# mLSTM outputs of a core's own queries: the state of the first six key tiles plus the scores of the last two, in place of scores over all eight tiles

### What does this kernel compute?

```python
    def step(carry, blk):
        C, n, m = carry
        qb, kb, vb, ib, fb = blk
        F = jnp.cumsum(fb, axis=1)
        a = ib - F
        m_t = F + jnp.maximum(m[:, None, :], lax.cummax(a, axis=1))
        logD = jnp.where(causal, F[:, :, None, :] + a[:, None, :, :] - m_t[:, :, None, :], -jnp.inf)
        s = jnp.einsum('bthd,bshd->btsh', qb, kb) * jnp.exp(logD)
        inter = jnp.exp(F + m[:, None, :] - m_t)
        num = jnp.einsum('btsh,bshv->bthv', s, vb) + inter[..., None] * jnp.einsum('bhvd,bthd->bthv', C, qb)
        den = jnp.sum(s, axis=2) + inter * jnp.einsum('bhd,bthd->bth', n, qb)
        h = num / jnp.maximum(jnp.abs(den), jnp.exp(-m_t))[..., None]
        m_end = m_t[:, -1]
        F_end = F[:, -1]
        w_end = jnp.exp(F_end[:, None, :] + a - m_end[:, None, :])
        decay = jnp.exp(F_end + m - m_end)
        C_new = decay[..., None, None] * C + jnp.einsum('bsh,bshv,bshd->bhvd', w_end, vb, kb)
        n_new = decay[..., None] * n + jnp.einsum('bsh,bshd->bhd', w_end, kb)
        return (C_new, n_new, m_end), h

    blocks = (to_chunks(q), to_chunks(k), to_chunks(v), to_chunks(i_raw), to_chunks(logf))
    (C, n, m), hs = lax.scan(step, (C0, n0, m0), blocks)
    return jnp.moveaxis(hs, 0, 1).reshape(B, T, H, Dh), C, n, m

def mlstm_branch(mq, mk, mv, mo, mif, b_if, g_norm, C0, n0, m0):
```

### What does the change do?

The mLSTM scores, their decay factors and the values are computed for the last two key tiles only. What the first six tiles give a query comes from their state: the keys' weights for these six are taken relative to the maximum after tile six (one more column of m_rows, broadcast with bc), the state sum is cut in two groups (six tiles and two tiles, in one PSUM bank), ScalarE copies the first to c_past, and the values start with a product of c_past and the queries scaled by inter_q. The denominator and the prompt's final state are completed on VectorE (memory_sum). mlstm_values moves from ahead of diff_max_all to behind the second fill, and mlstm_out from ahead of diff_sum to behind it. Buffers shrink from eight tiles to two.

```diff
--- before.py
+++ after.py
@@ -27,6 +27,7 @@
 HALO = CONV_W - 1
 
 FREE_TILES = NKT - 1 - -(-HALO // P)
+NEAR = NKT - FREE_TILES
 
 PARTS = ((0, 3), (3, FREE_TILES), (FREE_TILES, NKT))
 
@@ -216,7 +217,8 @@
     eps = sb("eps", [P, 1])
     a_col = sb("a_col", [P, NKT, H])
     a_cols = sb("a_cols", [DEC_T, H])
-    m_rows = sb("m_rows", [H, 2, OWN])
+    m_all = sb("m_rows", [H, 2, OWN + 1])
+    m_rows = m_all[:, :, 0:OWN]
     kv_s = sb("kv_s", [P, KV_TILES, DEC_T])
     lam = sb("lam", [P, 6])
     idx = sb("idx", [P, NPG], I32)
...
@@ -276,8 +278,12 @@
     hm = at_region(late, "hm", [P, H, OWN])
     hd = at_region(late, "hd", [P, H, OWN])
     sq_b = at_region(late, "sq_b", [P, H, OWN])
-    dec_w = at_region(late, "dec_w", [P, NKT, NQ])
-    p_m = at_region(late, "p_m", [P, NKT, NQ])
+    dec_w = at_region(late, "dec_w", [P, NEAR, NQ])
+    p_m = at_region(late, "p_m", [P, NEAR, NQ])
+    m_past = at_region(late, "m_past", [P, H])
+    inter_q = at_region(late, "inter_q", [P, H, NQ])
+    q_int = at_region(late, "q_int", [P, NQ])
+    c_past = at_region(late, "c_past", [P, DH + 1])
     s_t = at_region(late, "s_t", [P, NKT, 2, NQ])
     mx = at_region(late, "mx", [P, 2, NQ])
     wk = at_region(late, "wk", [P, NKT, DH])
...
@@ -877,7 +882,7 @@
                 product("bc", h)
                 if reused("bc", h):
                     pe.wait_ge(*freed("bc", h))
-                pe.matmul(bank("bc", h)[:, 0:2 * OWN], sel_row[:, h, :], m_rows[:].rearrange("r a t -> r (a t)"),
+                pe.matmul(bank("bc", h)[:, 0:2 * OWN + 1], sel_row[:, h, :], m_all[:].rearrange("r a t -> r (a t)")[:, 0:2 * OWN + 1],
                                  start=True, stop=True).then_inc(*T.step("bc", h))
             own_chunk("dq", 0)
             own_chunk("dq", 1)
@@ -892,27 +897,28 @@
 
             def mlstm_scores(h):
                 pe.wait_ge(*A.after("own", "mq", h // 2))
-                for i, (t0, t1) in enumerate(PARTS):
-                    product("ms", h, i)
-                    if reused("ms", h, i):
-                        pe.wait_ge(*freed("ms", h, i))
-                    out = bank("ms", h, i)
-                    for t in range(t0, t1):
-                        mm = pe.matmul(out[:, (t - t0) * NQ:(t - t0 + 1) * NQ], kt_m[:, h, t * P:(t + 1) * P],
-                                       q_m[:, h, Q0:OWN], start=True, stop=True)
-                    if i == 2:
-                        mm = pe.matmul(out[0:DEC_T, 2 * NQ:2 * NQ + DEC_T], kv_s[:, Z_MK + h, :], q_m[:, h, S0:DEC_T],
-                                       start=True, stop=True)
-                    mm.then_inc(*T.step("ms", h, i))
+                product("ms", h)
+                if reused("ms", h):
+                    pe.wait_ge(*freed("ms", h))
+                out = bank("ms", h)
+                for t in range(NEAR):
+                    pe.matmul(out[:, t * NQ:(t + 1) * NQ], kt_m[:, h, (FREE_TILES + t) * P:(FREE_TILES + t + 1) * P],
+                              q_m[:, h, Q0:OWN], start=True, stop=True)
+                pe.matmul(out[0:DEC_T, NEAR * NQ:NEAR * NQ + DEC_T], kv_s[:, Z_MK + h, :], q_m[:, h, S0:DEC_T],
+                          start=True, stop=True).then_inc(*T.step("ms", h))
 
             def mlstm_values(h):
 
                 pe.wait_ge(*V.after("p_m", h))
+                pe.wait_ge(*V.after("q_int", h))
+                pe.wait_ge(*A.after("c_past", h))
                 product("mnum", h)
                 if reused("mnum", h):
                     pe.wait_ge(*freed("mnum", h))
-                for t in range(NKT):
-                    mm = pe.matmul(bank("mnum", h)[:, Q0:OWN], v_m[:, t, h, 0:DH], p_m[:, t, :], start=(t == 0), stop=(t == NKT - 1))
+                out = bank("mnum", h)[:, Q0:OWN]
+                pe.matmul(out, c_past[:, 0:DH], q_int[:], start=True, stop=False)
+                for t in range(NEAR):
+                    mm = pe.matmul(out, v_m[:, FREE_TILES + t, h, 0:DH], p_m[:, t, :], start=False, stop=(t == NEAR - 1))
                 mm.then_inc(*T.step("mnum", h))
                 product("mden", h)
                 if reused("mden", h):
@@ -964,8 +970,10 @@
                 if reused("C", h):
                     pe.wait_ge(*freed("C", h))
                 out = bank("C", h)
-                for t in range(NKT):
-                    mm = pe.matmul(out[:, 0:DH + 1], wk[:, t, :], v_m[:, t, h, :], start=(t == 0), stop=(t == NKT - 1))
+                for t in range(FREE_TILES):
+                    pe.matmul(out[:, 0:DH + 1], wk[:, t, :], v_m[:, t, h, :], start=(t == 0), stop=(t == FREE_TILES - 1))
+                for t in range(FREE_TILES, NKT):
+                    mm = pe.matmul(out[:, 2 * DH:3 * DH + 1], wk[:, t, :], v_m[:, t, h, :], start=(t == FREE_TILES), stop=(t == NKT - 1))
                 mm.then_inc(*T.step("C", h))
 
             def sample_state(h):
@@ -1116,7 +1124,6 @@
                 diff_max(h)
                 state_of(h)
                 turn_rows("gate1", h)
-                mlstm_values(h)
                 diff_max_all(h)
                 if last:
                     memory_rows()
@@ -1124,6 +1131,7 @@
                 state_sum(h)
                 (sample_keys, sample_scores, sample_turn, memory_join)[h]()
                 fill()
+                mlstm_values(h)
                 if last:
                     value_sums(h)
                     exp_sums(h)
@@ -1425,11 +1433,15 @@
             for h in range(H):
                 act.wait_ge(*T.after("bc", h))
                 out = bank("bc", h)
-                act.activation(neg_m[:, h, :], out[:, 0:OWN], ACT.Copy, scale=-1.0).then_inc(*A.step("neg_m", h))
-                act.activation(exp_m[:, h, :], out[:, OWN:2 * OWN], ACT.Exp, scale=-1.0).then_inc(*A.step("bc", h))
+                act.activation(neg_m[:, h, :], out[:, 0:OWN + 1], ACT.Copy, scale=-1.0).then_inc(*A.step("neg_m", h))
+                act.activation(m_past[:, h:h + 1], out[:, OWN:OWN + 1], ACT.Copy).then_inc(*A.step("m_past", h))
+                act.activation(exp_m[:, h, :], out[:, OWN + 1:2 * OWN + 1], ACT.Exp, scale=-1.0).then_inc(*A.step("bc", h))
             for h in range(H):
                 act.wait_ge(*A.after("neg_m", h))
-                act.activation(w_col[:, :, h], a_col[:, :, h], ACT.Exp, bias=neg_m[:, h, OWN - 1:OWN]).then_inc(*A.step("w_col", h))
+                act.wait_ge(*A.after("m_past", h))
+                act.activation(inter_q[:, h, :], neg_m[:, h, Q0:OWN], ACT.Exp, bias=m_past[:, h:h + 1]).then_inc(*A.step("inter_q", h))
+                act.activation(w_col[:, 0:FREE_TILES, h], a_col[:, 0:FREE_TILES, h], ACT.Exp, bias=neg_m[:, h, OWN:OWN + 1]).then_inc(*A.step("w_past", h))
+                act.activation(w_col[:, FREE_TILES:NKT, h], a_col[:, FREE_TILES:NKT, h], ACT.Exp, bias=neg_m[:, h, OWN - 1:OWN]).then_inc(*A.step("w_col", h))
                 act.activation(w_s[:, h:h + 1], a_cols[:, h:h + 1], ACT.Exp, bias=neg_m[0:DEC_T, h, DEC_T - 1:DEC_T]).then_inc(*A.step("w_s", h))
                 act.activation(inter[:, h, :], neg_m[:, h, S0:DEC_T], ACT.Exp, bias=vec[:, V_M0 + h:V_M0 + h + 1]).then_inc(*A.step("inter", h))
 
@@ -1437,9 +1449,8 @@
 
                 act.wait_ge(*A.after("neg_m", h))
                 act.wait_ge(*V.after("dec", h))
-                for t in range(NKT):
-                    src = neg_m[:, h, Q0:OWN] if t < FREE_TILES else dec_w[:, t, :]
-                    act.activation(dec_w[:, t, :], src, ACT.Exp, bias=a_col[:, t, h:h + 1]).then_inc(*A.step("dec", h, t))
+                for t in range(NEAR):
+                    act.activation(dec_w[:, t, :], dec_w[:, t, :], ACT.Exp, bias=a_col[:, FREE_TILES + t, h:h + 1]).then_inc(*A.step("dec", h, t))
                 act.activation(d_s[:, h, :], d_s[:, h, :], ACT.Exp, bias=a_cols[:, h:h + 1]).then_inc(*A.step("dec_s", h))
 
             left = list(FILL)
@@ -1491,18 +1502,21 @@
                 diff_logits(h)
                 fill(1)
                 row_copy("gate1", h)
+                act.wait_ge(*T.after("C", h))
+                if h:
+                    act.wait_ge(*T.after("mnum", h - 1))
+                    act.wait_ge(*V.after("C", h - 1))
+                act.activation(c_past[:], bank("C", h)[:, 0:DH + 1], ACT.Copy).then_inc(*A.step("c_past", h))
                 act.wait_ge(*V.after("dall", h))
                 act.activation(s_t[:], s_t[:], ACT.Exp).then_inc(*A.step("p_d", h))
                 if h + 1 < H:
                     decay(h + 1)
-                act.wait_ge(*T.after("C", h))
-                act.activation(C_out[:, h, :], bank("C", h)[:, 0:DH + 1], ACT.Copy).then_inc(*A.step("C", h))
                 (sample_keys, lambda: None, sample_turn, lambda: None)[h]()
                 fill(1)
                 if h < H - 1:
                     row_copy("gate2", h)
                 if h == H - 1:
-                    act.wait_ge(*V.after("mj"))
+                    act.wait_ge(*V.after("mnum", h))
```

(42 more changed lines are left out.)

### What does the profiler show before the change?

How to read it: one execution, slowest core, us unless ns; L and a number is a source line. 1 busy time by engine, 2 the same in 40 slices (tenths; PEclk the granted TensorE clock), 3 DMA queues, 4 the chain that set the end, 5 groups by cost and what they waited for, 6 DMA issues and landing times.

```text
span 567.1 us, 10451 instructions; the slowest of 8 cores (559.4 to 567.1 us)
## 1 busy us (share of the span) xinstructions
PE 537.2 (95%) x3844; PEld 465.0 (82%) x3844; DVE 273.9 (48%) x648; ACT 150.3 (27%) x353; POOL 28.3 (5%) x23
## 2 busy tenths in 40 slices
PE   6699989999999999999999999999896999999995
PEld 5367657776788678889988888879896999999995
DVE  2346467949665136731665665653404334443004
ACT  2245602422300300003542424236226211112001
POOL 0100425000000000005000000000000000000000
PEclk9899989999999999999999999998997999999998
DMA  6988074340321014228953445334865598888871
GB/s 187 225 238 285 10 222 154 113 180 1 150 75 67 8 65 159 75 74 291 311 181 137 178 159 202 127 131 158 287 226 187 177 322 295 282 281 289 291 259 40
DMA packets 17873, 100.64 MB, mean 177 GB/s; under 512 B 2824, under 2 KB 3228, under 8 KB 7840
## 3 DMA queue, kind: packets, MB, share of 16 engines
q1 hardware_dynamic: 17088, 97.84, 51.3%
q0 software_dynamic: 720, 2.12, 1.3%
q10 hardware_dynamic: 16, 0.02, 0.0%
HBM read 98.30 MB, written 1.67 MB: 176 GB/s over the span
## 4 chain that ended last, share of the span: by engine, by line
PE 86%; DMA 4%; DVE 4%; issue 3%; ACT 2%; DVEq 0%; SPq 0%; ACTq 0%
PE ps L575 25%; PE ps L690 15%; PE ps L1254 7%; PE ps L728 5%; PE ps L729 5%; PE ps L730 5%; DMA w_raw<-weights 4%; PE ps L602 4%; PE ps L1032 3%; PE ps L1226 2%; PE ps L991 1%; PE ps L901 1%; PE ps L915 1%; PE ps L1185 1%; PE ps L633 1%
## 5 line engine op out<-in xcount | busy, mean ns | idle before, releaser
L575 PE MATMUL ps<-h,w_raw 128*128 128x134 f32 x640 | 73.5, 277 | 0.0
L575 PEld LDWEIGHTS ps<-h,w_raw 128*128 128x128 f32 x640 | 73.4, 189 | 0.0
L575 PE MATMUL ps<-ho,w_raw 128*128 128x134 f32 x448 | 56.0, 284 | 0.0
L575 PEld LDWEIGHTS ps<-ho,w_raw 128*128 128x128 f32 x448 | 54.1, 194 | 0.9 <-issue 0.5
L729 PE MATMUL ps<-w_raw_lo,x_hi 128*128 128x512 f32 x128 | 50.4, 393 | 0.0
L1629 DVE SCALAR_TENSOR_TENSOR ada_part<-w_raw,vec,ada_part 128x256 f32<-128x256 f32 x112 | 48.7, 508 | 0.1
L690 PE MATMUL ps<-x_hi,w_hi 128*128 128x512 f32 x128 | 44.5, 429 | 2.2 <-ACT x_hi L1305 2.1
L690 PE MATMUL ps<-x_lo,w_hi 128*128 128x512 f32 x128 | 40.3, 404 | 1.2 <-DVE x_lo L1649 1.2
L690 PE MATMUL ps<-x_hi,w_lo 128*128 128x512 f32 x128 | 41.0, 402 | 0.0
L1254 PE MATMUL ps<-g_ff,w_raw 128*128 128x134 f32 x352 | 40.4, 277 | 0.0
L1254 PEld LDWEIGHTS ps<-g_ff,w_raw 128*128 128x128 f32 x352 | 40.3, 190 | 0.0
(11 more groups left out here) (344 smaller groups left out, 825.0 us busy)
## 6 DMA issues: line engine op xcount, KB each, us to landing
w_raw<-weights SPq DMA_DIRECT2D x85, 1024.0 KB, 6.6
x<-x_prefix SPq DMA_DIRECT2D x8, 514.0 KB, 7.7
w_raw<-weights SPq DMA_DIRECT2D x4, 512.0 KB, 6.2
xo<-x_own SPq DMA_DIRECT2D x1, 536.0 KB, 7.1
y<-y SPq DMA_DIRECT2D x2, 268.0 KB, 2.3
state<-state_C POOLq DMA_DIRECT2D x1, 512.0 KB, 12.2
C_prompt<-C_out SPq DMA_DIRECT2D x1, 258.0 KB, 6.5
C_sample<-C_outs SPq DMA_DIRECT2D x1, 258.0 KB, 6.9
```

The lines of the kernel that those rows point to most:

```text
L575: mm = pe.matmul(out, w[:, k, :], rhs[:, k, :], start=(k == 0), stop=(k == kt - 1), skip_group_check=True)
```

### How long did it take before?

| | |
|---|---|
| time, median of 3 runs | 569.05 us (567.28 to 571.12) |
| the profiled execution's own time | 568.67 us |
| its span on the slowest core (core 2) | 567.1 us (the eight cores: 559.4 to 567.1) |
| PE busy | 537.2 us, 95% of the span |
| DVE busy | 273.9 us, 48% |
| ACT busy | 150.3 us, 27% |
| chain that ended last | PE 86%, DMA 4%, DVE 4%, issue 3%, ACT 2% |
| granted TensorE clock, core 2 | 0.979 |

### What was predicted before the run?

The prediction took TensorE to bound the kernel in the head loop: 11.2 us of removed products less 2.4 us of waiting for the column maxima gives 8.8 us saved, so 560.3 us, range 557.5 to 563.5.

### Did it help?

The kernel now needs 1.1% more time.

The changed kernel takes 1.0112 times the time of the kernel before, 95% interval 1.0066 to 1.0157: 574.2 and 577.3 us against a median of 568.9 us. The other four of its six runs (589 to 638 us, some cores at a much lower clock) were disturbed and are left out of the ratio and of all that follows. The forecast was 560.3 us, 557.5 to 563.5.

The account below looks back on a forecast made before the run.

Parts of the forecast that it names:

- The clock: Head loop: TensorE bounds it, busy 25.98 of 26 us at full granted clock in the second head's window.
- What leaves: Head loop, TensorE: scores lose 6.15 us and values 5.06 us in four heads, 11.2 us together.
- The wait for the maxima: Head loop: TensorE, at dall earlier, waits for the last diag_t, 0.6 us per head, 2.4 us in four.
- the fill to hide behind: Head loop: c_past, p_d and the denominator are hidden behind the second fill; no time was put on them.
- The strongest counter-case: Head loop: c_past's copy ahead of exp p_d and VectorE's moved order stall every head about 3 us; 570 us, no own chance.
- The later stages: After the head loop: they shift as a whole; the up-projection, TensorE busy all 60 us, does not wait for weights.

### Why was the prediction wrong?

**The clock was the step that failed.** The prediction expected 8.8 us less, 560.3 us, by taking TensorE's clock in the head loop to stay full and pricing a wait at its own length. The half clock (1.2 of 2.4 GHz) in the head loop cost 6.6 us on the mean of the cores, adding up 1 - granted clock over the loop, and it is the main cause of the missing gain: with dense products, which nobody reads, put into the two waits, the clock stayed full on all eight cores, the loop fell from 108.9 to 102.4 us, and the kernel from 1.0112 times the kernel before to 0.994 times. The kernel before, with its arithmetic untouched and only the two moves made, got stretches at half clock of the same kind and was 1.53% slower. Before a stretch the engine had waited 0.7 to 0.9 us for the column maxima (1.4 to 1.5 us with only the moves made, once 3.2) or 2.7 us for memory_join, and had run products of two rows or two columns next to the wait. The kernel before ran those same small products in the loop, with 2 us of values between them, and kept its clock. Not every wait was followed by a stretch: a core of the changed kernel had five such waits and one to five stretches, and the kernel before kept its clock behind 0.8 us ahead of memory_join. How much of it is the wait and how much the light work next to it, the runs don't separate.

The Trainium skill, page "TensorE: Matmul & The Clock Gate", section "HAM oscillation — how this bites in real kernels", tells of a loop in which each wait for data sends the engine back to the lower clock, so that the next part starts slow. This trace agrees in kind, with a granted clock of 0.50 behind waits and 1.00 with both covered, but here the waits are for VectorE, of 0.7 to 2.7 us, and not each was followed by the lower clock.

**What leaves was sized somewhat too high.** Six of eight score tiles and five of eight value products were put at 11.2 us, from the busy time of their groups. From start to start in one head, the scores went from 1.99 to 0.65 us and the values from 1.87 to 0.67: 2.54 us a head, 10.2 us in four. A group's busy time holds the tail of its last product, which overlaps with what follows.

**The wait for the maxima was foreseen, and a little longer.** The forecast was 0.6 us in each head, 2.4 in all; it is 0.7 to 0.9, 3.2 in all. The chain on VectorE ran as described: mx, the weights, the next head's decay, mq_max, diag_t, with 1.44 us from mx to mq_max and 1.66 us from there to the end of diag_t where 1.4 and 1.65 were put. The forecast's own terms give more than 0.6 us: dall began at 312.75 us in the kernel before, and 3.6 us earlier is 309.15, not 309.4, against a diag_t near 310.0.

**One wait was missed.** In the last head memory_join needs mem_r from VectorE. It had cost 0.8 us; in the changed kernel it costs 2.7, because on VectorE mem_r now stands behind memory_sum, and that behind ScalarE's copy of c_past and the state sum. VectorE's wait there, core 3:

```profile
368.23 0.35 DVE L1844 SCALAR_TENSOR_TENSOR p_m_sum<-q_int,c_past,p_m_sum 128x130 f32<-128x130 f32 x1 [2.86 <-ACT c_past L1509]
```

The prediction had said that c_past had the fill to hide behind, which is true of the values and not of this chain. Two short waits of the loop before, 1.1 us together, are gone. So the waits add 4.0 us in all, not 2.4.

The loop on the mean of the cores: 108.4 - 10.2 + 4.0 + 6.6 = 108.8 us, measured 108.9. The forecast amounts to 108.4 - 8.8 = 99.6 us. Of the 9.3 us between, 6.6 are the half clock, 1.6 the longer waits and 1.0 the work that was sized too high.

**The strongest counter-case named the wrong wait.** It had stalls of 3 us in every head from the copy of c_past and VectorE's new order, 570 us. The wait in every head was for the column maxima, and 0.7 to 0.9 us; the copy of c_past held TensorE up once, in the last head, by way of memory_join. That the kernel came out slower is no merit of that case: the clock behind the waits, which it does not have, made them dear.

**The cores also reach the loop later, and the cause of that is open.** In three traces of programs built on the kernel before (two of it, one with the moves) the cores reach the head loop at 270.9 to 271.3 us on the mean; in five traces built on the changed one at 272.5 to 275.7. In the first pair of traces this is 4.8 of the 5.9 us that the mean span grew by, so that it, and not the loop, turns "no gain" into "slower". Two things make up most of it. The first key product starts at 14.7 to 15.1 us in the one kind and at 16.6 to 17.1 in the other, 2.2 us later in the first pair. And between it and the loop TensorE spends more time at half clock: it cost 3.81 us there in the kernel before and 6.15 us in the changed one, 3.8 to 4.3 against 4.6 to 6.2 over the eight traces. Why the clock falls more often there, the runs don't show. ScalarE's first operation on x on core 0, in the kernel before:

```profile
12.50 1.15 ACT L1305 ACTIVATE x_hi<-x,ada 128x1024 fp32r<-128x1024 f32 x1 [1.46 <-DVE ada L1612]
```

and in the changed kernel:

```profile
15.60 1.15 ACT L1313 ACTIVATE x_hi<-x,ada 128x1024 fp32r<-128x1024 f32 x1 [3.80 <-DMA x<-x_prefix]
```

The first piece of x lands later and is now what the operation waits for. Its issue (4.71 us before, 4.45 in the changed kernel on that core) is not later. From 4 to 10 us the DMA engines moved 218 to 231 GB/s on the mean of the cores in the three traces of the one kind and 131 to 156 in the five of the other. The program made longer by 255 idle waits started as late, at 16.9 us. What else differs was not tried.

**The later stages moved nearly as a whole, as said.** From the loop to the end it is 184.3 us before and 185.0 after. On single cores it was more: core 4, the slowest of the changed kernel, took 4.3 us longer there (187.7, not 183.4), 3.3 us of it at half clock.

### What carries over to other kernels?

When work is taken from TensorE, ask what it was hiding. A wait of under 1 us between small products cost more in clock behind it (1.7 us for a short stretch, though not after each wait) than in itself, so a wait that opens in a dense loop should be priced with a stretch at half clock, and the cheapest answer is to put real products there: here even useless ones gained 1.7% over the changed kernel (0.994 over 1.0112), though that is still only 0.6% over the kernel before, where 1.5% was forecast. Sizes of removed work are best read from start to start in a timeline, and a late start or another shift ahead of the change is worth measuring apart, since it can be as large as the effect.

### What did the runs show of the hardware?

- TensorE's granted clock went to 0.50 for a stretch on all eight cores in all three traces of the changed program with its waits open (the lengthened one included): behind waits of 0.7 to 0.9 us between small products, or, on two cores of the lengthened one, only around the wait of 2.7 us. It never did in the loop of the kernel before or with both waits covered. All levels in the traces are 0.50 and 1.00. The Trainium skill, page "TensorE: Matmul & The Clock Gate", section "Part 1: The HAM clock gate (the "warmup" mystery)", says that this gate has two states, 1.2 and 2.4 GHz, and that the low one is the default which activity lifts. The windows of 1 us agree on the two levels, with 0.50 or 1.00 in all but the first and last of a stretch.
- A short stretch cost 1.7 us in two different places: the loop with one is 104.2 us, with none 102.4; the part from the broadcast of the maxima rows (bc) to the loop takes 10.0 us on cores with full clock there and 11.6 on cores with a stretch, before and after.
- Where memory_join's wait came soon after a stretch, some cores had one long stretch over both (core 1 of the changed kernel, 363.3 to 377.0 us) and others two short ones (core 0, 365.4 to 368.8 and 372.2 to 375.6). The loops of the changed kernel's first trace took 107.8 to 107.9 us on the cores with three short stretches and up to 111.2 on the others.
- The first piece of x, issued at 4.4 to 4.7 us on the mean of the cores in all eight traces, landed at 11.9 to 12.2 us in the three traces of programs built on the kernel before and at 14.1 to 14.8 in the five of the changed ones. From 4 to 10 us the DMA engines of core 0 were busy for 0.76 of the time in the kernel before and 0.83 in the changed one, and moved 239 and 146 GB/s: as busy, they moved less. This is observed, not explained.
